# The gain row of the memory norm: broadcast by TensorE over 128 cleared rows in place of one row, and eight idle products in place of four

## The chip, the cores and the metric

One core of one Trainium2 chip runs the whole kernel. The metric is the device time of one execution in microseconds (us); lower is better. The time shown for a kernel is the median of its runs.

## What is computed

One block of a transformer with 256 tokens and a model width of 2048, in float32. In the reference, cut to what matters here:

```
def rms_norm(x, g):
    y = x * lax.rsqrt(jnp.mean(x * x, axis=-1, keepdims=True) + EPS)
    return y * g

xn  = rms_norm(x, norm_mix_g);  z = xn @ w_in            # 2048 -> some 9,700 columns
h   = x + (gated differential attention and sparse attention of z) @ w_out
kv  = rms_norm(mem, norm_mem_g) @ w_xkv                  # mem: 256 x 2048, w_xkv: 2048 x 1024
h   = h + cross_attention(rms_norm(h, norm_x_g) @ w_xq, kv) @ w_xo
h   = h + peer_ffn(rms_norm(h, norm_ffn_g))              # gathers rows of U and V by a top-k
out = rms_norm(h, norm_final_g)
```

The change concerns the very first step, `norm_mem_g` in `rms_norm(mem, norm_mem_g)`. The last step, `peer_ffn`, picks 8 x 16 rows of each of two tables for each token and is the bulk of the kernel's memory traffic.

## The kernel before

The kernel is one program of five instruction streams (TensorE, VectorE, ScalarE, GpSimd, SyncE), written by hand in the order in which each engine runs it; semaphores stand between them. Nothing plans it at run time. Products of weights are done as three products of split halves (`hi` and `lo`, lines 772 to 774). A weight tile of 2048 x 512 comes in 8 pieces (`PIECES`) through a ring of four buffers (`wraw`); ScalarE copies a piece to its high half (`hi`, line 1363), VectorE subtracts to get the low half (`lo`, line 1814) and TensorE multiplies it (`part`).

**The order at the start.** The first tile is `w_xkv` on the memory.

- GpSimd builds the identity `ident` and some masks (lines 540 to 554), then issues small transfers.
- SyncE issues, in turn, quarters of `mem` (line 415) and the pieces of `w_xkv` (line 426). A piece beyond the ring's four waits until VectorE has split the piece that held its buffer.
- ScalarE issues the load of `norm_mem_g`, 2048 numbers, to partition 0 of the tile `gmem` (line 1369); then it waits for the constants, and does one small activation (`warm`, line 1371), which brings a load of the function table. Then come the piece copies and, between them, the copies of transposed memory out of the PSUM banks (line 1376).
- VectorE writes a row of ones into `tmp3[0:1, 0:128]` (line 1781), then the small constants `inv` and `lamb` (lines 1783, 1784). Then, for each quarter q of the columns, `mem_gain(q)` (line 1835) multiplies two blocks of 128 memory rows by the gains in PSUM bank 4 + q and writes `mng`. Its instructions are in the order `mem_gain(0)`, `lo(-3)`, two `evac_lo` (line 1823), `mem_gain(1)`, `lo(-2)`, two `evac_lo`, `lo(-1)`, `mem_gain(2)`, `lo(0)`, `mem_gain(3)`.
- TensorE runs eight idle products of `ident` (`keep_warm(8)`, line 800), whose result nobody reads, while the data comes. Then it waits for the ones and the gain row, and broadcasts the gain row over the partitions: four products of a stationary 1 x 128 row of ones with a moving 1 x 512 quarter of `gmem` (line 807). Then it transposes the first quarter of `mng` (line 750), runs `keep_warm(4, 0)`, and starts `part` 0.

A float32 product shows in the profile as two MATMUL records: the four products of line 807 are 8 records, eight idle products are 16, the eight transposes of a quarter are 8.

After `part` 0 TensorE transposes the second quarter, and does `part` 1; before `part` 2 it waits for `lo(-1)`. After the projections and attention come the routing and the gathers of `peer_ffn` (lines 620 and 629), whose rows VectorE (L2331) and TensorE (L1243) use.

Of the kernel before, what the change touches and what calls it, by code (L numbers as in the profile page):

```python
# [37 lines left out]
P = 128  # L38
# [4 lines left out]
NW = 512  # L43
# [119 lines left out]
def block_program(nc, x, mem, positions, norm_mix_g, w_in, lq1, lk1, lq2, lk2, subln_g, cmp_pos, ck1, ck2,  # L163
# [3 lines left out]
    with ctx:  # L167
        def sb(name, shape, dt=F32):
            return ctx.enter_context(nc.sbuf_tensor(name, shape, dt))

        def sem(name):
            return ctx.enter_context(nc.semaphore(name))
# [41 lines left out]
        gmem, gmix, square_a = (big[:, n * D:(n + 1) * D] for n in (1, 2, 3))  # L214
# [77 lines left out]
        tmp3 = sb("tmp3", [P, 3 * N_DK])  # L292
# [35 lines left out]
        B = [psum[:, n * NW:(n + 1) * NW] for n in range(8)]  # L328
# [2 lines left out]


        mem_landed = [sem(f"mem_landed{q}") for q in range(4)]
        gmem_landed, gmem_ready, ones_ready = sem("gmem_landed"), sem("gmem_ready"), sem("ones_ready")
        x_landed = [sem(f"x_landed{q}") for q in range(4)]
        gmix_landed = [sem(f"gmix_landed{q}") for q in range(4)]
        small_landed, w1_landed, gx_landed, h_landed = map(sem, ("small_landed", "w1_landed", "gx_landed", "h_landed"))
# [398 lines left out]
        def _(pe):  # L736
# [55 lines left out]
            def quarter_transposes(base, src, first, q):  # L792
                for c in range(C):
                    pe.wait_ge(xn_done, first + 2 * q + c + 1)
                    transposes(base + 2 * q + c, [(src[c][:, (4 * q + t) * P:(4 * q + t + 1) * P], t * P) for t in range(4)])

            def keep_warm(count, bank=7):

                for _ in range(count):
                    nc.tensor.matmul(B[bank][:, 0:P], ident[:, :], ident[:, :], start=True, stop=True)  # L800
# [3 lines left out]
            pe.wait_ge(ones_ready, 1)  # L804
            pe.wait_ge(gmem_landed, 16)
            for q in range(4):
                nc.tensor.matmul(B[4 + q], tmp3[0:1, 0:P], gmem[0:1, q * NW:(q + 1) * NW], start=True, stop=True).then_inc(gmem_ready, 1)
            quarter_transposes(G_MEM, mng, N_MEM, 0)
            keep_warm(4, 0)
            for n in range(PIECES):  # L810
                if n % 2 == 0:
                    quarter_evacuated(G_MEM, n // 2)
# [40 lines left out]
            for t in range(2):  # L853
                pe.wait_ge(blk_ready, t + 1)
                for l in range(CMP_LEN // 2):
                    last = nc.tensor.matmul(B[5 + t][:, 0:60], w1[:, t, l, :], blk[:, t, l, :, :].rearrange("p g n -> p (g n)"),
                                            start=(l == 0), stop=(l == CMP_LEN // 2 - 1))
# [44 lines left out]
            with pe.Fori(0, N_G) as g:  # L902
                for j in range(2):
# [60 lines left out]
                    for c in range(C):  # L964
                        for t in range(2):
# [3 lines left out]
                                                    start=True, stop=True)  # L969
# [356 lines left out]
            for p in range(EVENS):  # L1326
                last_landed(pe, 2 * p)
                pe.wait_ge(diag_ready, (UNITS - 1) * 16 + (p + 1))
                for n in range(4) if p < EVENS - 1 else (2, 3):
                    last = nc.tensor.matmul(B[n], diag[:, p % RING, :], last_slot(2 * p)[:, n * NW:(n + 1) * NW],  # L1330
                                            start=False, stop=(p == (EVENS - 2 if n < 2 else EVENS - 1)))
# [4 lines left out]
        def _(act):  # L1336
# [28 lines left out]
            def next_cols(n, cols, following):  # L1365

                return cols if n + AHEAD < PIECES else following

            nc.scalar.dma_start(gmem[0:1, :], norm_mem_g[0].rearrange("(o d) -> o d", o=1)).then_inc(gmem_landed, 16)
            act.wait_ge(consts_ready, 1)  # L1370
            A(warm[:, :], ident[:, 0:1], ACT.Square)
# [395 lines left out]
        def _(dve):  # L1767
            V = nc.vector
# [9 lines left out]
            dve.sem_inc(dot_done, RING)  # L1778
            dve.sem_inc(v_used, RING)

            V.memset(tmp3[0:1, 0:P], 1.0).then_inc(ones_ready, 1)
            for i in range(ROPE_HALF):
                V.memset(inv[:, i:i + 1], ROPE_INV[i])
            link(V.memset(lamb[:, :], 0.0))
# [686 lines left out]
```

## Time and profile before

| | |
|---|---|
| median of 3 runs | 2157.5 us (2157.24 to 2157.95) |
| own time of the profiled execution | 2159.91 us |
| its span, first to last instruction | 2158.2 us |
| mean granted TensorE clock | 0.995 |
| TensorE products busy | 1865.3 us, 86% of the span |
| VectorE busy | 1291.1 us, 60% |
| ScalarE busy | 585.2 us, 27% |
| GpSimd busy | 718.3 us, 33% |

A busy share is an average over stages with different limits, so it does not say what a change in the first microseconds is worth. The granted clock is given as a share of TensorE's full 2.4 GHz: 1.00 is 2.4 GHz, 0.50 is 1.2 GHz. Busy intervals of consecutive products overlap in the records, so the time from one start to the next, or the length of a run of equal products, tells more than the mean duration of one.

### The profile page before, as it was taken

How to read it: one execution, taken by the hardware profiler on the slowest of the kernel's cores; microseconds unless marked ns; L12 is line 12 of the kernel's file. 1: busy time of each engine (PE TensorE's matmuls, PEld its weight loads, DVE VectorE, ACT ScalarE, POOL GpSimd, SP SyncE). 2: the span in 40 equal slices, each digit the busy share in tenths (PEclk: the TensorE clock that was granted, in tenths of full speed). 3: DMA queues.
4: the chain of work that ended last, by engine and by line, in shares of the span. 5: the costliest groups of instructions: out<-in, count | busy, mean ns of one | idle time of the engine just before them, and what ended most of it. 6: DMA issues, size and time to landing. Idle time of an engine off the chain costs nothing.

```text
span 2158.2 us, 22196 instructions
## 1 busy us (share of the span) xinstructions
PE 1865.3 (86%) x6551; PEld 1110.0 (51%) x6551; DVE 1291.1 (60%) x2180; ACT 585.2 (27%) x1064; POOL 718.3 (33%) x624
## 2 busy tenths in 40 slices
PE   9999999999999999999977777777777777777777
PEld 7888888888888786544422222222222222222222
DVE  6554557788766546776356556556556556556444
ACT  5544445555544443111111111111111101111101
POOL 2000010010000002755455445445455545545542
PEclk9999999999999999999999999999999999999999
DMA  8667753444456678999999999999999999999997
GB/s 281 186 176 212 223 155 103 132 126 126 136 174 236 191 238 308 400 411 398 421 422 421 421 422 421 422 422 422 422 422 422 422 422 422 422 422 422 421 421 327
DMA packets 164611, 699.85 MB, mean 324 GB/s; under 512 B 15633, under 2 KB 25905, under 8 KB 98257
## 3 DMA queue, kind: packets, MB, share of 16 engines
q0 software_dynamic: 74176, 537.35, 60.2%
q1 hardware_dynamic: 90384, 161.89, 24.1%
q8 instruction: 24, 0.39, 0.1%
q14 instruction: 25, 0.20, 0.0%
q10 hardware_dynamic: 2, 0.01, 0.0%
HBM read 697.10 MB, written 2.10 MB: 324 GB/s over the span
## 4 chain that ended last, share of the span: by engine, by line
PE 54%; DMA 39%; issue 4%; DVE 1%; POOL 1%; ACT 0%; POOLq 0%; DVEq 0%; ACTq 0%
DMA v_ring<-in_peer_v_dram,idx_v 33%; PE banks L1243 10%; PE banks L772 10%; PE banks L774 10%; PE banks L773 10%; DMA big<-in_peer_u_dram,idx_u 6%; PE banks L1212 4%; PE banks L750 1%; PE banks L894 1%; PE banks L1133 1%; DVE big L2331 1%; PE banks L878 1%; PE banks L885 1%; POOL v_ring L629 1%; PE banks L1180 1%
## 5 line engine op out<-in xcount | busy, mean ns | idle before, releaser
L1243 PE MATMUL banks<-v_ring,kxT 128*128 128x512 f32 x1920 | 883.0, 604 | 270.1 <-DMA v_ring<-in_peer_v_dram,idx_v 268.9
L2331 DVE SCALAR_TENSOR_TENSOR big<-big,xn 128x2048 f32<-128x2048 f32 x256 | 586.8, 2292 | 418.6 <-DMA big<-in_peer_u_dram,idx_u 411.1
L1243 PEld LDWEIGHTS banks<-v_ring,kxT 128*128 128x128 f32 x1920 | 347.5, 190 | 803.0 <-ACT kxT L1718 394.8
L620 POOL DMA_INDIRECT big<-in_peer_u_dram,idx_u x256 | 361.3, 1411 | 206.3 <-DVE big L2331 103.8
L629 POOL DMA_INDIRECT v_ring<-in_peer_v_dram,idx_v x240 | 284.0, 1183 | 412.5 <-PE banks L1243 369.2
L1814 DVE TENSOR_TENSOR ws<-wraw,ws 128x1024 fp32r<-128x1024 f32 (+1 forms) x248 | 294.9, 1195 | 189.0 <-ACT ws L1363 186.1
L1718 ACT ACTIVATE kxT<-ident,ga 128x128 f32<-128x128 f32 x240 | 95.4, 401 | 955.4 <-PE banks L1243 952.8
L1363 ACT ACTIVATE ws<-wraw 128x1024 fp32r<-128x1024 f32 (+1 forms) x248 | 254.5, 1032 | 220.5 <-PE banks L774 201.6
L772 PE MATMUL banks<-ws,xr 128*128 128x512 f32 x736 | 295.3, 401 | 0.9 <-DVE h L2105 0.9
L774 PE MATMUL banks<-ws,xr 128*128 128x512 f32 x736 | 288.3, 392 | 0.0
L773 PE MATMUL banks<-ws,xr 128*128 128x512 f32 x736 | 287.6, 391 | 0.0
L772 PEld LDWEIGHTS banks<-ws,xr 128*128 128x128 f32 x736 | 139.3, 189 | 32.6 <-DVE ws L1814 2.3
L774 PEld LDWEIGHTS banks<-ws,xr 128*128 128x128 f32 x736 | 138.6, 188 | 30.2
L773 PEld LDWEIGHTS banks<-ws,xr 128*128 128x128 f32 x736 | 139.0, 189 | 26.8
L572 POOL TENSOR_TENSOR rstd<-msq,nhalf 128x1 f32<-128x1 f32 x9 | 6.2, 703 | 307.3 <-DVE msq L1801 218.3
L609 POOL TENSOR_TENSOR ms<-ms,nhalf 128x2 f32<-128x2 f32 x8 | 5.5, 691 | 229.1 <-DVE ms L2004 229.1
L772 PE MATMUL banks<-ws,orr 128*128 128x512 f32 x192 | 76.4, 398 | 0.4 <-DVE ws L1814 0.3
L774 PE MATMUL banks<-ws,orr 128*128 128x512 f32 x192 | 74.9, 390 | 0.0
L773 PE MATMUL banks<-ws,orr 128*128 128x512 f32 x192 | 74.9, 390 | 0.0
L583 POOL COPY att<-big 128x256 f32<-128x256 f32 x8 | 5.8, 768 | 194.5 <-DVEq L1946 194.5
L1488 ACT ACTIVATE att<-att,nmx 128x128 f32<-128x128 f32 (+1 forms) x96 | 42.8, 447 | 57.4 <-DVE nmx L1971 57.4
L2338 DVE TENSOR_TENSOR ga<-act_u,gw 128x16 f32<-128x16 f32 x16 | 2.8, 175 | 86.8 <-ACT act_u L1712 86.8
(316 smaller groups left out, 1517.4 us busy)
## 6 DMA issues: line engine op xcount, KB each, us to landing
wraw<-in_w_in_dram SPq DMA_DIRECT2D x152, 512.0 KB, 3.7
wraw<-in_w_out_dram SPq DMA_DIRECT2D x32, 512.0 KB, 4.1
wraw<-in_w_xkv_dram SPq DMA_DIRECT2D x16, 512.0 KB, 7.0
wraw<-in_w_branch_da_dram SPq DMA_DIRECT2D x16, 512.0 KB, 3.8
wraw<-in_w_branch_nsa_dram SPq DMA_DIRECT2D x16, 512.0 KB, 4.2
wq<-in_peer_wq_dram SPq DMA_DIRECT2D x10, 512.0 KB, 13.0
wraw<-in_w_xq_dram SPq DMA_DIRECT2D x8, 512.0 KB, 3.7
wb<-in_peer_wq_dram SPq DMA_DIRECT2D x8, 512.0 KB, 7.0
```

What stands on the lines that cost most here:

```text
L620: nc.gpsimd.indirect_dma_start(u_ring[:, r, :], None, peer_u[0], bass.IndirectOffsetOnAxis(ap=idx_u[par][:, j:j + 1], axis=0)).then_inc(u_ ...
L629: nc.gpsimd.indirect_dma_start(v_ring[:, r, :], None, peer_v[0], bass.IndirectOffsetOnAxis(ap=idx_v[par][:, j:j + 1], axis=0)).then_inc(v_ ...
L772: nc.tensor.matmul(dst, hi, w_h, start=(n == first and k == 0), stop=False)
L773: nc.tensor.matmul(dst, hi, w_l, start=False, stop=False)
L774: last = nc.tensor.matmul(dst, lo, w_h, start=False, stop=(n == final and k == KS - 1))
L1212: last = nc.tensor.matmul(B[c], xf[:, n * KS + k, c * P:(c + 1) * P], raw_pieces[raw_slot(g)][:, k, :], start=(n == 0 and k == 0), stop=(n ...
L1243: last = nc.tensor.matmul(V_BANKS[c][n], diag[:, r, :], v_ring[:, r, n * NW:(n + 1) * NW], start=(first and j == 0), stop=(final and j == ...
L1363: A(ws[:, q % WR, 0, :, 0:cols], wraw[:, q % WR, :, 0:cols], ACT.Copy).then_inc(w_hi, 1)
L1488: last = A(Pr[x][:, u % 2, m * nk:(m + 1) * nk], Sc[x][:, u % 2, m * nk:(m + 1) * nk], ACT.Exp, bias=nmx[:, u % 2, m:m + 1], accum_out=sum ...
L1718: A(diag[:, j % RING, :], ident[:, :], ACT.Copy, scale=ga[:, par, j:j + 1]).then_inc(diag_ready, 1)
L1814: V.tensor_tensor(ws[:, q % WR, 1, :, 0:cols], wraw[:, q % WR, :, 0:cols], ws[:, q % WR, 0, :, 0:cols].bitcast(F32), ALU.subtract).then_in ...
L2331: V.scalar_tensor_tensor(out=u_ring[:, r, :], in0=u_ring[:, r, :], scalar=1.0, in1=xn3[:, par, :], op0=ALU.mult, op1=ALU.mult, accum_out=d ...
```

## The change

Three things change. VectorE clears the whole tile `gmem`, 128 partitions x 2048 numbers, as its first instruction, and fills the ones on all 128 partitions. ScalarE waits for the clearing before it issues the load of the gain row into partition 0. TensorE's four broadcasting products take 128 rows, of which 127 are zero in the moving operand, where they took one. And the idle products behind the first quarter's transposes become eight.

```
-        gmem_landed, gmem_ready, ones_ready = sem("gmem_landed"), sem("gmem_ready"), sem("ones_ready")
+        gmem_clear, gmem_landed, gmem_ready, ones_ready = map(sem, ("gmem_clear", "gmem_landed", "gmem_ready", "ones_ready"))
...
             pe.wait_ge(ones_ready, 1)
             pe.wait_ge(gmem_landed, 16)
             for q in range(4):
-                nc.tensor.matmul(B[4 + q], tmp3[0:1, 0:P], gmem[0:1, q * NW:(q + 1) * NW], start=True, stop=True).then_inc(gmem_ready, 1)
+                nc.tensor.matmul(B[4 + q], tmp3[:, 0:P], gmem[:, q * NW:(q + 1) * NW], start=True, stop=True).then_inc(gmem_ready, 1)
             quarter_transposes(G_MEM, mng, N_MEM, 0)
-            keep_warm(4, 0)
+            keep_warm(8, 0)
...
+            act.wait_ge(gmem_clear, 1)
             nc.scalar.dma_start(gmem[0:1, :], norm_mem_g[0].rearrange("(o d) -> o d", o=1)).then_inc(gmem_landed, 16)
...
-            V.memset(tmp3[0:1, 0:P], 1.0).then_inc(ones_ready, 1)
+            V.memset(gmem, 0.0).then_inc(gmem_clear, 1)
+            V.memset(tmp3[:, 0:P], 1.0).then_inc(ones_ready, 1)
```

## Rows read from the trace of the kernel before

**Rows 1.** The page: chain that ended last, share of the span.

```profile
PE 54%; DMA 39%; issue 4%; DVE 1%; POOL 1%; ACT 0%; POOLq 0%; DVEq 0%; ACTq 0%
```

**Rows 2.** Timeline, first 23 us: start, length, instruction, idle before.

```profile
1.34 0.52 ACTq L1369 DMA_DIRECT2D big<-in_norm_mem_g_dram  x1
...
1.73 0.17 DVE L1781 MEMSET tmp<- 1x128 f32 x1 [1.73 <-PEq L2461]
...
1.90 1.28 ACT L1371 ACT_TABLE_LOAD   x1 [1.90 <-issue]
...
6.52 1.29 DVE L1835 TENSOR_TENSOR mng<-big,banks 128x512 f32<-128x512 f32 x2 [4.48 <-PE banks L807]
...
7.00 1.06 ACT L1363 ACTIVATE ws<-wraw 128x1024 fp32r<-128x1024 f32 x1 [3.60 <-DMA wraw<-in_w_xkv_dram]
...
8.08 1.23 DVE L1814 TENSOR_TENSOR ws<-wraw,ws 128x1024 fp32r<-128x1024 f32 x1 [0.28 <-ACT ws L1363]
...
11.78 0.69 DVE L1823 TENSOR_TENSOR orr<-banks,orr 128x512 fp32r<-128x512 f32 x1 [0.16 <-ACT orr L1376]
...
20.47 1.06 ACT L1363 ACTIVATE ws<-wraw 128x1024 fp32r<-128x1024 f32 x1 [1.46 <-DMA wraw<-in_w_xkv_dram]
...
22.77 1.22 DVE L1814 TENSOR_TENSOR ws<-wraw,ws 128x1024 fp32r<-128x1024 f32 x1
```

**Rows 3.** Chain that ended last, first 30 us: start, length, what.

```profile
5.33 3.89 PE banks L807 x8
9.22 1.90 PE banks L750 x8
11.11 1.36 PE banks L800 x8
12.57 0.47 PE banks L772
...
19.47 0.47 PE banks L772
...
28.82 0.87 PE banks L750 x8
```

**Rows 4.** Stretches: busy time of each engine, granted clock, DMA share, GB/s.

```profile
8.40:8.50 0.10, 0.10 (x2) 0.00 (x0) 0.10 (x1) 0.00 (x0) 0.10 (x2) 1.00 0.96 353
...
8.60:8.70 0.10, 0.10 (x1) 0.00 (x0) 0.10 (x1) 0.00 (x0) 0.10 (x1) 0.50 1.07 415
...
12.00:12.10 0.10, 0.10 (x3) 0.10 (x3) 0.10 (x1) 0.10 (x1) 0.00 (x0) 1.00 1.20 410
```

**Rows 5.** VectorE's clearings by shape, and its 2048-wide operation: busy us, mean ns.

```profile
L1936 DVE MEMSET att<- 128x128 f32 x1 | 0.2, 165 | 0.1
L1784 DVE MEMSET lamb<- 128x8 f32 x1 | 0.1, 65 | 0.0
...
L2331 DVE SCALAR_TENSOR_TENSOR big<-big,xn 128x2048 f32<-128x2048 f32 x256 | 586.8, 2292 | 418.6 <-DMA big<-in_peer_u_dram,idx_u 411.1 <-issue 2.9 <-DVE vmem L2214 2.1
```

**Rows 6.** DMA queue 10, the gain row's, in 4.1:4.2 and 4.5:4.6.

```profile
q10 hardware_dynamic: 1, 0.01, 25.8%
...
q10 hardware_dynamic: 1, 0.00, 0.6%
```

**Rows 7.** DMA issues of 0 to 12 us: KB each, median us to landing.

```profile
big<-in_nsa_cmp_pos_dram POOLq DMA_DIRECT2D x2, 8.0 KB, 5.2
```

**Rows 8.** Waits of TensorE's products from 12 to 900 us, the longest.

```profile
PE banks L750 <- ACT big L1477: 1.4, 1, 1.4
```

**Rows 9.** Chain that ended last, 318 to 335 us.

```profile
323.48 2.37 PE banks L750 x10
...
329.62 0.23 PE banks L772
```

**Rows 10.** Stretches of 320.5 to 325.5 us, columns as in rows 4.

```profile
320.50:322.50 2.00, 1.39 (x13) 1.04 (x12) 0.38 (x2) 1.05 (x6) 0.00 (x0) 1.00 1.00 333
322.50:325.50 3.00, 2.02 (x11) 2.05 (x11) 0.49 (x3) 2.87 (x6) 0.00 (x0) 0.51 0.15 56
```

## Prediction

> **What bounds the kernel now.** I read the page first. It shows TensorE busy for 86% of the span and a chain that is 54% TensorE and 39% DMA [rows 1]. The chain is one long serial story: projections and attention on TensorE for some 950 us, then the gathers of U and V, whose indices come out of the first part. Nothing in the second part can start before the first has ended, so a delay at the start reaches the end in full, unless a wait for data that arrives on its own clock swallows it. To look for such a wait I read the waits of TensorE's products from 12 to 900 us. The longest is one of 1.4 us for ScalarE [rows 8], whose work hangs on TensorE's own; no product there waits for a transfer. So TensorE is the pacer, and microseconds won or lost before the first `part` count once each.
>
> The first 20 us therefore need the timeline and the chain, read together. Eight idle products end at 5.33. At that moment the gain row is there already: the four broadcasts follow at once, 8 records in 3.89 us, then the eight transposes in 1.90 us, then `keep_warm(4, 0)`, 8 records in 1.36 us, and `part` 0 at 12.57 [rows 3]. What `part` 0 needs is the last low half of the transposed memory, which VectorE finishes at 11.78 + 0.69 = 12.47 [rows 2]. So there are two ropes from the transposes to `part` 0, one over ScalarE and VectorE, and one that is TensorE's own idle products; before, they end together. After `part` 0 the second quarter's transposes, ScalarE, VectorE and `part` 2 at 19.47 follow on this chain, each after the other, so it shifts as a block.
>
> The third view is the granted clock. It is 1.00 until 8.5, falls to 0.50 by 8.6, while the one-row broadcasts run back to back, and is 1.00 again at 12.0 [rows 4]. The eight transposes run in it: 1.90 us, where later ones take 0.87 us at the full clock [rows 3], which is 0.11 us a record.
>
> **The change part by part.**
>
> *Clearing `gmem`.* VectorE's first instruction now starts at 1.73 [rows 2] and clears 2048 numbers in each partition. No such clearing is in the trace. From below: 128x8 takes 65 ns and 128x128 takes 165 ns [rows 5], so 0.83 ns for each further number, and 0.17 + 1920 x 0.83 ns = 1.8 us. From above: VectorE's 128x2048 multiply-add takes 2.29 us [rows 5]. I take 2.1 us. It ends at 1.73 + 2.1 = 3.8.
>
> The Trainium skill (VectorE: DVE Perf Modes, Zero memsets can be issued as uint32) says that a clearing takes one cycle for each element whatever its type. At the page's 0.96 GHz that is an estimate of 2.13 us, and the sum would be the same within 0.1 us. The two short rows would make it 1.8 us; no row here has the long one.
>
> *The load of the gain row.* ScalarE issued it at 1.34 [rows 2]; now it goes out some 0.1 us after the clearing, at 3.95, 2.6 us later. Before, its data packet was on an engine in the slice of 4.1 and its last packet, the semaphore's, in the slice of 4.5 [rows 6]: 3.2 us from issue to landing. The nearest other load of the same size, GpSimd's of 8 KB that was issued between 3.4 and 4.9, took 5.2 us [rows 7]. These two are the bounds, landing at 7.15 or 9.15. The same instruction is the nearer row; but the DMA engines are at a share of about 1 by then [rows 4], so I take 3.55 us, landing at 7.5. Before, it landed at about 4.55 and had 0.8 us of cover under the idle products, which is used up. The broadcasts start at 7.5 in place of 5.33: **+2.2 us**, with TensorE idle.
>
> Behind the waiting load in ScalarE's queue stand the table load (1.28 us from 1.90) and one small activation; the table load now runs from 4.5 to 5.8, and ScalarE's next work was at 7.00, where it waited for a piece of weights [rows 2]. That wait hides it; without that cover it would cost the excess over 7.00. In VectorE's queue the ones, `inv` and `lamb` are 2.1 us late, and the next real work was at 6.52: nothing.
>
> *The broadcasts.* Columns set the length of a product, not rows: a transpose's record, with 128 rows and 128 columns, takes 0.11 us at the full clock, and four times that is the 0.43 us that a one-row record of 512 columns took while the clock was 1.00. So 8 take 3.45 us. Before they took 3.89 because the last ran into the fall of the clock [rows 3, 4]. If the clock stays: 7.5 + 3.45 = 10.95, **-0.44 us**. With one row in 128 at work the clock fell under them; with all rows in use the engine works as it does in every `part`, where the clock is full. I take it that it holds.
>
> *The transposes and what follows.* At the full clock 0.87 to 1.04 us in place of 1.90, ending at 11.95. ScalarE and VectorE then need about 1.6 us after the last transpose, as before 12.47 - 11.1 = 1.4 and some more since two copies now queue: data ready at 13.55. `keep_warm(8, 0)` is 16 records of 0.11 us at the full clock, 1.75 us, until 13.7; it is the longer rope by a little, and `part` 0 starts at 13.8. From the end of the broadcasts to `part` 0 that is 2.85 us in place of 12.57 - 9.22 = 3.35: **-0.5 us**. From below the doubled idle products cost nothing (if the data come later than they do), from above 8 records x 0.11 = 0.9 us.
>
> *Moved past queues.* VectorE's first `mem_gain` goes from 6.52 to some 8.7 and the first split from 8.08 to 10.0 [rows 2]. SyncE issues the fifth piece on that split, so 1.9 us later. That piece was copied at 20.47 after a wait of 1.46 us for it, and split only at 22.77, 1.2 us after it was copied [rows 2]. If its whole lateness came through, 0.7 us would be left beyond that cover, and everything else is 1.2 us later too: nothing. No GpSimd work waits for any of this.
>
> *Sum.* +2.2 - 0.44 - 0.5 = **+1.2 us**, at `part` 0 and, by the first part, at the end. The profiled execution took 2159.91 with a span of 2158.2; it would take 2161.1 and span 2159.4. It lies 2.4 us above the median of the runs, so the forecast goes by the median: 2157.5 + 1.2 = **2158.7 us**.
>
> **The rivals.**
>
> *A. The clock falls anyway.* Between 5.33 and 7.5 TensorE is now idle, where it was busy. In this trace a stretch in which it was busy for 1.39 of 2 us, to 322.5, was followed by a granted clock of 0.51 [rows 10]. If the clock falls at 8.56 and rises at 11.97 as before, 2.5 records of the broadcasts are done by 8.56, 4 more at 0.85 us by 11.97, the last 1.5 by 12.6, and `part` 0 follows 2.85 later, at 15.45: +2.9, **2160.4 us**. The same time would come if cleared rows counted for nothing and the change did not do what it says. For it: the gap. Against it: the products after it are dense. Chance 0.28, and my forecast 0.48.
>
> *B. The gain row lands early.* It can't land before its issue of 0.52 us has ended, at 4.45. If it lands by 5.33, the idle products still cover it, and only the two gains are left: -0.94, **2156.6 us**. That asks for a landing within 1.4 us of the issue, where the row of the load itself says 3.2 [rows 2, 6]. Chance 0.05. The Trainium skill (DMA: Bandwidth & Descriptors, its table of fixed and variable time) gives some 2.0 us as the fixed part of a transfer; by that estimate the load would land at 5.95 and the kernel take 2157.2. The trace of this load disagrees, with 3.2 us for 8 KB.
>
> *C. The other half-clock stretch moves.* From 322.6 to 329.4 the clock is half [rows 9, 10]: ten transposes of 128 columns take 2.37 us where 1.1 would do, and nine products take 325.85 to 329.62, 3.8 us for 9 x 0.23 = 2.1. That is 3 us on the chain. A shift of 1.2 us may move the sparse work before it so that the clock doesn't fall: 2158.7 - 3.0 = **2155.7 us**; or a stretch of this kind may appear elsewhere and cost as much, 2161.7. For it: the fall isn't tied to an instruction of the program. Against it: the runs of before lie within 0.7 us of each other. Chance 0.09 for the first, 0.04 for the second.
>
> *D. Slower by over 0.2%.* The gain row lands as late as the upper bound, 9.15 or later, and the clock has fallen by then: 3.3 records by 11.97 and 4.7 at 0.43, broadcasts done at 14.0, `part` 0 at 16.9: +4.3, **2161.8 us**. If the clock rose only after them, 8 x 0.85 us, +6.3. It decides from a landing at about 9.1 on. The 3.2 us row speaks against it. Chance 0.06.
>
> **How the numbers follow.** A difference of 0.2%, 4.3 us, is about what a measurement of this kernel can tell from no change. The range takes in the forecast with its bounds (clearing 1.8 to 2.3, landing from 3.2 us), A, B and the first C, and ends just below D: 2155.6 to 2161.6. Only D and the tail of C end over +0.2%, and nothing but C with B together comes near -0.2%: same 0.92, slower 0.06, faster 0.02.
>
> **What the profile would show.** VectorE's clearing at 1.73 for about 2.1 us; the gain row's issue at 3.9; the broadcasts at 7.5 as 8 records of 0.43 us; the clock 1.00 at 8.6 to 12, the transposes in about 1.0 us and `keep_warm` in 1.75; `part` 0 at 13.8 and `part` 2 about 1.2 us later than 19.47, at 20.7; from there on everything late by the same. A clock of 0.50 in that stretch is A. Broadcasts at 5.4 are B, at 9.1 or later D. The forecast is wrong in its base if the shift at `part` 2 is not the shift at the end, which a look at the stretch of 320 to 330 us would show first.

## The result and the profile after

| | |
|---|---|
| kernel after | 2163.12 us median of 20 runs (2159.97 to 2164.27) |
| kernel before, run beside it | 2159.28 us median of 20 runs (2156.88 to 2162.59) |
| ratio | 1.0014, 95% interval 1.0008 to 1.0020 |
| span of the profiled execution after | 2162.1 us |

The kernel after is 1.7 to 4.3 us slower, 3.0 us at the ratio and 3.8 us by the two medians. (Below, a difference in us between two kernels goes by the ratio.) The 3.0 us are less than the 0.2% that I took as the limit of the measurement, and only the upper end of the interval reaches it, so "no change" by that bound held; but the size was forecast at +1.2 us and the time lies above the range of 2155.6 to 2161.6. The middle of before has moved as well, from 2157.5 in three runs to 2159.28 in twenty: 1.8 of the 4.4 us by which the forecast of 2158.7 was missed are there, and 2.6 in the change.

The chain that ended last, in its first 25 us, of the kernel after; it answers to [rows 3] (start, length, what):

```profile
2.14 1.78 DVE big L1782
3.93 4.71 DMA big<-in_norm_mem_g_dram
8.78 5.80 PE banks L807 x8
14.58 0.87 PE banks L750 x8
15.45 1.79 PE banks L800 x16
17.24 0.30 PE banks L772
...
23.97 0.47 PE banks L772
```

The chain now runs over the clearing and the load, both off it before. The broadcasts start at 8.78 and take 5.80 us. From their end to `part` 0 it is 2.66 us, where the kernel before needed 3.35. `Part` 0 starts at 17.24 in place of 12.57, and `part` 2 at 23.97 in place of 19.47 [rows 3], 4.50 us later.

The timeline of the kernel after, for the instructions that are new or moved (compare [rows 2]):

```profile
1.59 3.78 PE L800 MATMUL banks<-ident 128*128 128x128 f32 x16 [1.59 <-POOL nhalf L543]
...
2.14 1.76 DVE L1782 MEMSET big<- 128x2048 f32 x1 [2.14 <-issue]
...
3.93 0.51 ACTq L1370 DMA_DIRECT2D big<-in_norm_mem_g_dram  x1
...
4.48 1.28 ACT L1372 ACT_TABLE_LOAD   x1 [4.48 <-DVE big L1782]
...
6.96 1.06 ACT L1363 ACTIVATE ws<-wraw 128x1024 fp32r<-128x1024 f32 x1 [0.98 <-DMA wraw<-in_w_xkv_dram]
...
8.78 5.80 PE L807 MATMUL banks<-big,tmp 128*128 128x512 f32 x8 [3.41 <-DMA big<-in_norm_mem_g_dram]
```

The last line is the loss: TensorE idle for 3.41 us, and 8 records of 512 columns in 5.80 us, 0.73 each on the average, where 0.43 is the full clock. In the trace the first four start 0.85 to 0.98 us apart and the last three take 0.43 each. The first line belongs to it: the idle products ahead of the gap, 16 records in 3.78 us, took 0.23 us each, where 0.11 is the full clock. So in this execution the clock did not fall in the gap; it had not risen yet, and rose during the broadcasts, at about 13 us. ScalarE's table load is later, but ends before the piece that ScalarE waits for; that cover held.

That the shift goes through the kernel as a block shows 320 us later. The chain of the kernel after there, against [rows 9]:

```profile
327.95 2.37 PE banks L750 x10
...
334.11 0.23 PE banks L772
```

The ten transposes begin 4.47 us later (323.48 before), the full pace returns 4.49 us later, and the half-clock stretch is still there with its 2.37 us. The same activation of ScalarE (line 1636, after 1637) starts at 898.90 before and at 903.44 after, 4.54 us later. The spans differ by 3.9 us at the end, so some 0.6 us of the shift are lost in the gathers.

### The profile page after: what moved, and what is told of

Its sections match the earlier page's. It is cut to its first block, busy times and chain, and to the rows that moved or that the text cites. A ratio compares the mean times of both kernels' runs of the same rounds, so it can differ in the third digit from the quotient of the medians.

```text
span 2162.1 us, 22213 instructions
## 1 busy us (share of the span) xinstructions
PE 1866.0 (86%) x6559; PEld 1109.4 (51%) x6559; DVE 1292.3 (60%) x2181; ACT 585.1 (27%) x1064; POOL 717.8 (33%) x624
## 4 chain that ended last, share of the span: by engine, by line
PE 54%; DMA 38%; issue 4%; DVE 2%; POOL 1%; ACT 0%; POOLq 0%; DVEq 0%; ACTq 0%
DMA v_ring<-in_peer_v_dram,idx_v 32%; PE banks L1243 11%; PE banks L772 10%; PE banks L774 10%; PE banks L773 10%; DMA big<-in_peer_u_dram,idx_u 6%; PE banks L1212 4%; PE banks L750 1%; PE banks L894 1%; PE banks L1133 1%; DVE big L2333 1%; PE banks L878 1%; PE banks L885 1%; POOL v_ring L629 1%; PE banks L1180 1%
## 5 line engine op out<-in xcount | busy, mean ns | idle before, releaser
L620 POOL DMA_INDIRECT big<-in_peer_u_dram,idx_u x256 | 354.5, 1385 | 211.3 <-DVE big L2333 109.4
L629 POOL DMA_INDIRECT v_ring<-in_peer_v_dram,idx_v x240 | 288.4, 1202 | 407.6 <-PE banks L1243 366.6
## 6 DMA issues: line engine op xcount, KB each, us to landing
wq<-in_peer_wq_dram SPq DMA_DIRECT2D x10, 512.0 KB, 12.6
```

The source lines that it names most:

```text
L620: nc.gpsimd.indirect_dma_start(u_ring[:, r, :], None, peer_u[0], bass.IndirectOffsetOnAxis(ap=idx_u[par][:, j:j + 1], axis=0)).then_inc(u_ ...
L629: nc.gpsimd.indirect_dma_start(v_ring[:, r, :], None, peer_v[0], bass.IndirectOffsetOnAxis(ap=idx_v[par][:, j:j + 1], axis=0)).then_inc(v_ ...
```

## The experiments

In a first series of four kernels each was timed beside the kernel before.

**The late load alone.** The clearing and the wait, on the kernel before.

```
+            act.wait_ge(gmem_clear, 1)
             nc.scalar.dma_start(gmem[0:1, :], ...).then_inc(gmem_landed, 16)
...
+            V.memset(gmem, 0.0).then_inc(gmem_clear, 1)
             V.memset(tmp3[0:1, 0:P], 1.0).then_inc(ones_ready, 1)
```

> The kernel before with only the clearing of the gain tile and the wait of the load for it; one-row products and four idle products stay. Theory (the late load is the loss, and the 128 rows bring nothing back because TensorE has stood idle and is at half pace when the row lands): the load goes out at about 3.9 and lands at about 8.6 as in the kernel after, the 8 records of the broadcasts take 5.5 to 6.9 us from 8.8, part 2 starts 4.5 to 6 us later than in the kernel before, and the time is 3 to 6 us longer. Rival (the 128-row products themselves are slower than the one-row products): the broadcasts take 3.5 to 3.9 us from 8.8 as before, part 2 starts some 3.5 us later, and the time is about 2 us less than that of the kernel after.

Measured: 2165.54 us, ratio 1.0025 (1.0015 to 1.0036), 5.4 us over before and the longest of all the kernels here. The chain of this kernel:

```profile
3.94 4.86 DMA big<-in_norm_mem_g_dram
...
8.93 7.16 PE banks L807 x8
16.10 1.90 PE banks L750 x8
18.00 1.71 PE banks L800 x8
19.70 0.52 PE banks L772
```

Here all 8 records run at half pace, 7.16 us or 0.9 each, and the transposes and idle products after them as well. The load lands as late as in the kernel after, so between these two profiles the 128 rows win 2.5 us at `part` 0 (17.24 against 19.70), and the late load loses more than that. The theory held in direction and was too small: the broadcasts took 7.16 us where I gave at most 6.9, and `part` 2 starts at 27.2, 7.7 us later than in the first profile of before, where I gave 4.5 to 6. The rival, that the 128-row products are slower in themselves, fell: one-row products were slower here.

**The 128 rows alone.** The row loads at once to a spare row; the products read the cleared tile, so this kernel leaves the memory's gain out and its keys and values are zero. Four idle products. Against the kernel after:

```
-            act.wait_ge(gmem_clear, 1)
-            nc.scalar.dma_start(gmem[0:1, :], ...)
+            nc.scalar.dma_start(square_a[0:1, :], ...)
...
             pe.wait_ge(gmem_landed, 16)
+            pe.wait_ge(gmem_clear, 1)
...
-            keep_warm(8, 0)
+            keep_warm(4, 0)
```

> The 128-row products and the clearing without the late load: the gain row is loaded at once to a spare row that nobody reads, and the products read the cleared tile, so the memory's keys and values come out as zero; four idle products. Theory (rows decide the clock under the broadcasts, the load's lateness is the whole loss): the broadcasts start at 5.4, take 3.45 us, the granted clock stays 1.00 over them and the transposes, which take 0.9 to 1.0 us; part 0 starts at 11.4 to 11.8 in place of 12.57, and the time is 0.8 to 1.2 us shorter than before, which is at the edge of what can be measured. Rival (cleared rows count for nothing, the clock falls as before): the clock is 0.50 from about 8.6 and part 0 starts at 12.5 or later.

Measured: 2157.58 us, ratio 0.9988 (0.9979 to 0.9997), 2.6 us faster than before. Its chain:

```profile
5.38 4.26 PE banks L808 x8
9.64 0.45 PE banks L750 x4
...
12.13 0.47 PE banks L772
```

The theory held in direction: with the row there in time, cleared rows do count, the transposes are at the full clock, and `part` 0 starts at 12.13, later than the 11.4 to 11.8 that I gave. Two more things missed. The broadcasts took 4.26 us, not 3.45: the idle products ran at half pace here too, and so did the first two records of the broadcasts, so the clock rose under them. And the time gained 2.6 us where this start is only 0.44 us earlier than the 12.57 of the first profile of before. Neither profile stands for its kernel as a whole: the profiled execution here took 2159.65 us, the second longest of eleven (2154.86 to 2159.76), and of before there are starts much later than 12.57, as a second profile shows below.

**A bridge over the gap.** The kernel after with eighteen idle products ahead of the broadcasts in place of eight.

```
-            keep_warm(8)
+            keep_warm(18)
             pe.wait_ge(ones_ready, 1)
```

> The kernel after with eighteen idle products ahead of the broadcasts in place of eight, so that TensorE is busy until the gain row lands. Theory (the broadcasts run at half pace because TensorE was idle before them): the 8 records take 3.4 to 3.9 us in place of 5.8, part 2 starts 1.5 to 2.4 us earlier than in the kernel after, and the time is about 2 us shorter than that of the kernel after, still 1.5 to 3 us longer than before. Rival (the half pace comes from the 128 rows or from the busy DMA queues): the broadcasts take 5.5 us or more again.

Measured: 2160.10 us, ratio 1.0002 (0.9993 to 1.0011). The chain:

```profile
3.94 4.74 DMA big<-in_norm_mem_g_dram
8.81 3.67 PE banks L807 x8
12.48 0.87 PE banks L750 x8
13.36 1.79 PE banks L800 x16
15.14 0.30 PE banks L772
```

The load is as late as in the kernel after, but the broadcasts take 3.67 us, 2.13 us less. In this execution too the idle products began at half pace; with ten more of them TensorE was busy until 8.65, the last of them ran at full pace, and the broadcasts behind them as well. So the half pace was the price of the idle time before the broadcasts, whether the clock falls in it or only fails to rise. `Part` 2 started at 21.85, 2.1 us earlier than in the kernel after. The kernel comes out 0.4 us over before (-1.5 to +2.4), which is less than the 1.5 to 3 us that I gave.

**Four idle products again.**

```
-            keep_warm(8, 0)
+            keep_warm(4, 0)
```

> The kernel after with four idle products behind the transposes in place of eight. In the kernel after the 16 records took 1.8 us and ended at 17.24, where part 0 started; the low halves were ready at 16.98. Theory: without them part 0 starts at about 17.05 in an execution like that one, 0.2 to 0.3 us earlier, and the time is the same within the spread. Rival (the idle products keep the clock up for part 0): part 0's products run at 0.43 us pitch in place of 0.23, and part 2 starts later by 1 us or more.

Measured: 2163.34 us, ratio 1.0017 (1.0008 to 1.0026), the same as the kernel after. In its profile it is 2.49 us from the end of the broadcasts (15.36) to `part` 0 (17.85), where eight gave 2.66: behind a full clock the doubled idle products cost 0.17 us. Nothing of the rival shows. This execution also shows the clock in the gap, in stretches of 1 us (columns as in [rows 4]; the clock is the third number from the end):

```profile
6.00:7.00 1.00, 0.00 (x0) 0.00 (x0) 0.00 (x0) 0.07 (x1) 1.00 (x3) 1.00 1.06 410
7.00:8.00 1.00, 0.00 (x0) 0.00 (x0) 0.00 (x0) 0.99 (x1) 1.00 (x3) 0.98 1.04 393
8.00:9.00 1.00, 0.37 (x1) 0.40 (x2) 0.00 (x0) 0.00 (x0) 1.00 (x3) 0.50 1.05 386
9.00:10.00 1.00, 1.00 (x2) 0.43 (x2) 0.00 (x0) 0.00 (x0) 1.00 (x3) 0.50 1.04 363
```

It was full (the last of the idle products took 0.11 us each), and fell to 0.50 at about 8 with TensorE idle since 5.0, and the broadcasts ran under it: 6.73 us. So the kernel after starts in two ways, with a clock that has not risen before the gap, as in its first profile, and with one that has risen and falls in it, as here.

A second series of four was run beside the kernel before again.

**The kernel before, once more.** No edit.

> The kernel before, once more, for a second profile of it. Theory (the moment at which TensorE's clock rises is not tied to the program, so executions differ at the start): the broadcasts' 8 records start near 5.4 and take between 3.45 and 6.9 us, other than the 3.89 of the first profile, with part 0 between 12.2 and 16. Rival (the start repeats from execution to execution): 3.9 us, and part 0 at 12.6.

Measured: 2162.68 us in its one run. The chain:

```profile
5.37 7.12 PE banks L807 x8
12.49 1.90 PE banks L750 x8
14.39 1.71 PE banks L800 x8
16.09 0.52 PE banks L772
...
23.63 0.47 PE banks L772
```

This is the same program as in [rows 3], and `part` 0 starts 3.52 us later, `part` 2 4.16 us later: 7.12 us for the broadcasts and 16.09 for `part` 0 are just above what the theory gave. The broadcasts run at half pace throughout. The granted clock of the same execution reads otherwise (columns as in [rows 4]):

```profile
5.40:8.50 3.10, 3.10 (x4) 1.39 (x5) 0.99 (x2) 1.06 (x1) 3.10 (x7) 1.00 1.06 406
9.00:12.00 3.00, 3.00 (x5) 0.87 (x3) 0.94 (x1) 0.00 (x0) 2.08 (x4) 1.00 1.06 348
```

It reads 1.00, while eight records of 512 columns take 7.12 us. The view shows full speed as long as the trace holds no change; the idle products at 1.6 to 5.3 also read 1.00 at 0.23 us a record, twice the 0.11 of the full clock. At the start of a trace the pace of equal products tells the clock, not this column.

**Eight idle products in the kernel before**, `keep_warm(4, 0)` made `keep_warm(8, 0)`.

> The kernel before with eight idle products behind the first quarter's transposes in place of four, and nothing else. Theory (the idle products are the longer rope at the half clock only): behind transposes at half pace the 16 records would take 1.4 to 3.4 us in place of 1.36, part 0 starts 0.2 to 1.7 us later than in an execution of before with the same clock, and the time is 0 to 1.5 us longer. Rival (they raise the clock earlier and pay for themselves): no difference or up to 1 us less.

Measured: 2163.07 us, ratio 1.0008 (0.9999 to 1.0017). In its profile they stood in the way, at half pace:

```profile
12.49 1.90 PE banks L750 x8
14.39 3.12 PE banks L800 x16
```

3.12 us where four took 1.71 in the execution above with the same start: `part` 0 starts at 17.51 against 16.09, 1.4 us later. But most of that comes back. There the first products of `part` 0 took 0.43 us each, at half pace; here they take 0.23 from the first on, and `part` 2 starts at 24.15 against 23.63. So this edit costs 0.17 us behind a full clock and, between these two profiles, 0.5 us behind a half one. The rival (the idle products raise the clock earlier and pay for themselves) was right for the larger part. The time is 1.7 us over before (-0.2 to +3.7); the interval just reaches no difference.

**One broadcast behind the transposes**, in the kernel before.

```
-            for q in range(4):
+            for q in range(3):
                 nc.tensor.matmul(B[4 + q], tmp3[0:1, 0:P], gmem[0:1, ...])
             quarter_transposes(G_MEM, mng, N_MEM, 0)
+            for q in range(3, 4):
+                nc.tensor.matmul(B[4 + q], tmp3[0:1, 0:P], gmem[0:1, ...])
             keep_warm(4, 0)
```

> The kernel before with the fourth broadcast moved behind the first quarter's transposes; the load, the one-row products and the four idle products stay. Theory (TensorE is the pacer from the broadcasts to part 0): the transposes start one broadcast, 0.86 us, earlier at the full clock or 1.7 us at half, and part 0 with them unless the fourth broadcast, which now stands among the idle products, makes TensorE the longer rope: part 0 at about 12.4 to 12.6 after 0.86 + 1.4 us behind the transposes, no more than 0.5 us gained. Rival: the move helps in full, 0.9 to 1.7 us.

Measured: 2161.49 us, ratio 1.0005 (0.9996 to 1.0015). No gain: in its profile the transposes start at 10.78, 1.7 us earlier than the 12.49 of the same kind of start, but the fourth broadcast (2.00 us) and the idle products (2.01 us) follow at half pace and `part` 0 waits for them until 16.69. The 12.4 to 12.6 that I gave was for an execution at the full clock, which this was not.

**The load at half time.** The kernel of the 128 rows alone, with the clearing in two halves and the load behind the first. Again the memory's gain is left out.

```
-            V.memset(gmem, 0.0).then_inc(gmem_clear, 1)
+            V.memset(gmem[:, 0:1024], 0.0).then_inc(gmem_clear, 1)
+            V.memset(gmem[:, 1024:2048], 0.0).then_inc(gmem_clear, 1)
...
+            act.wait_ge(gmem_clear, 1)
             nc.scalar.dma_start(square_a[0:1, :], ...)
...
-            pe.wait_ge(gmem_clear, 1)
+            pe.wait_ge(gmem_clear, 2)
```

> The kernel of the 128-row products on the cleared tile, with the clearing in two halves and the load of the spare row waiting for the first half only: the load goes out at about 3.0, between the 1.34 of before and the 3.93 of after. The products read the cleared tile, so the memory's keys and values are zero. Theory (a later issue meets fuller queues, so each microsecond of lateness costs more than one): it lands 3.8 to 4.4 us after its issue, at 6.8 to 7.4, between the 3.2 us of before and the 4.7 us of after, and TensorE stands idle for 1.4 to 2 us. Rival (the flight is a constant 4.7 us when the load is issued behind any clearing, or 3.2 us as before): landing at 7.7 or at 6.2.

Measured: 2161.45 us, ratio 1.0003 (0.9994 to 1.0012). The load was issued at 2.87, its last packet was in the slice of 7.7, and the broadcasts started at 8.30. That is 4.9 us of flight to the last packet: outside what the theory gave, and nearer to the rival's constant, but not equal to it either, since the kernel after, 1.06 us later in issue, had its last packet only 0.4 us later, in the slice of 8.1, 4.2 us after its issue. Half the clearing bought back 0.48 us of 3.4.

The third series asks what makes the flight long, and whether the 128 rows can be had without it.

**Fewer bytes ahead of the load.** The kernel after, with SyncE's second quarter of memory and what follows it held until the clearing is done.

```
+                        if n == 2:
+                            sp.wait_ge(gmem_clear, 1)
                         for q in {0: (0,), 2: (1,), 4: (2, 3)}[n]:
                             mem_quarter(q)
```

> The kernel after, with SyncE's second quarter of memory and all its later transfers held back until the gain tile is cleared, so that fewer bytes stand in the DMA queues when the gain row is issued at 3.93. Theory (the longer flight is the queue ahead of the load): it lands some 3.2 us after its issue, at 7.1 to 7.4, as in the kernel before, the broadcasts start 1.2 to 1.5 us earlier than at 8.78, and the time is about 1 us less than that of the kernel after, if the held transfers are not late themselves. Rival (the flight depends on when it is issued, not on what is ahead): landing at 8.1 and more, and broadcasts at 8.6 or later.

Measured: 2161.59 us, ratio 1.0009 (1.0000 to 1.0018). The issue is at 3.94 as in the kernel after, and the row lands earlier. In its chain:

```profile
3.94 3.99 DMA big<-in_norm_mem_g_dram
8.06 5.32 PE banks L809 x8
```

The semaphore's packet of DMA queue 10 was in the slice of 7.2 in place of 8.1, 3.3 us after the issue, near the 3.2 of before. By the chain the flight is 3.99 us, where it was 4.71 in the kernel after and 4.55 to 4.92 in the four other profiles with an issue at 3.94. So what is ahead of the load lengthens its flight, by 0.6 to 0.9 us. It isn't only how many transfers that are: at half time four of SyncE's were ahead and a fifth went out with it, and the packet took 4.9 us, more than the 4.2 behind six in the kernel after. The broadcasts started 0.72 us earlier, less than the 0.9 us by which the packet did and less than the 1.2 to 1.5 I gave. The kernel is 1.1 us faster than the kernel after by the two ratios, as the theory had it, but that lies within their intervals. The Trainium skill (DMA: Bandwidth & Descriptors, Queues, rings and completion order) says that a DMA engine takes turns between its queues, a packet at a time. By that rule a load with a queue of its own waits for turns, and not for all that was issued before it; this run agrees with a wait for what is ahead, and does not tell how it is shared out.

**The copied row.** The row loads at once to a spare row, the tile is cleared meanwhile, VectorE copies the row over in quarters. Four idle products. Against the kernel after:

```
-            act.wait_ge(gmem_clear, 1)
-            nc.scalar.dma_start(gmem[0:1, :], ...)
+            nc.scalar.dma_start(square_a[0:1, :], ...)
...
-            pe.wait_ge(gmem_landed, 16)
             for q in range(4):
+                pe.wait_ge(gmem_clear, q + 2)
...
+            dve.wait_ge(gmem_clear, 1)
+            dve.wait_ge(gmem_landed, 16)
+            for q in range(4):
+                V.tensor_copy(gmem[0:1, q * NW:(q + 1) * NW], square_a[0:1, ...]).then_inc(gmem_clear, 1)
```

> The 128-row products without the late load: the gain row is loaded at once to a spare row, the tile is cleared meanwhile, and VectorE copies the row over in four quarters as soon as both are there; four idle products. Theory (only the late load made the change a loss): the copies of 0.4 to 0.6 us each start at 4.6 to 4.8, the broadcasts start at 5.4, part 0 starts at 12.1 to 13.0 in any execution, in place of 12.57 or 16.09 before, and the time is 1 to 3 us shorter than before. Rival (the copies on VectorE and their semaphores cost what the clock gives): broadcasts from 6.5 or later, and no gain.

Measured: 2157.89 us (2156.91 to 2159.19 in 11 runs), ratio 0.9991 (0.9981 to 1.0000): 1.9 us less than before by the ratio and 0.8 by the medians. The interval just reaches no difference, so a gain over before is likely and not shown; over the kernel after the gain is clear. Beside the one that leaves the gain out, it is the only kernel here that comes out below both. The timeline of it:

```profile
1.34 0.52 ACTq L1369 DMA_DIRECT2D big<-in_norm_mem_g_dram  x1
...
4.39 1.43 DVE L1789 COPY big<-big 1x512 f32<-1x512 f32 x4 [0.21 <-DMA big<-in_norm_mem_g_dram]
...
8.91 1.04 PE L750 MATMUL banks<-ident,mng 128*128 128x128 f32 x8
```

The four copies take 1.43 us in the shadow of the idle products and of the first broadcast, the broadcasts run from 5.37 for 3.70 us, and `part` 0 starts at 11.57, earlier than the 12.1 to 13.0 that I gave. None of its eleven runs lies above 2159.19, while 11 of the 27 runs of before beside it lie above 2161.3: the late start of before does not appear.

**More idle products at the start**, `keep_warm(12)` for `keep_warm(8)` in the kernel before.

> The kernel before with twelve idle products ahead of the broadcasts in place of eight. Theory (in about half of the executions the clock has not risen when the eight idle products end at 5.3, and then the one-row products never raise it): the idle products end between 6.2 and 7.2 with the clock full, the broadcasts take 3.5 to 4.5 us, part 0 starts between 13.2 and 15, and the slow kind of execution is gone; the time is 0 to 1.5 us less than before. Rival (the one-row products let it fall anyway within the broadcasts, and the extra idle products are paid on top): the time is the same as before or up to 1 us more.

Measured: 2160.13 us (2158.99 to 2162.95), ratio 1.0004 (0.9995 to 1.0013). In its profile the idle products end at 6.07, the last of them at full pace, so the clock has risen. But it falls again during the broadcasts, which take 4.92 us, more than the theory's 4.5, and the transposes take 1.90 us again; `part` 0 at 14.60. The profiled execution, 2162.44 us, is the second longest of the eleven, so the late kind is not gone either. No gain, as in the rival.

**The kernel after, once more.** No edit.

> The kernel after, once more, for a second profile of it. Theory (the kernel after has no execution as good as the good ones of before, since the gap before the broadcasts costs the clock in any case): the 8 records of the broadcasts start at 8.6 to 8.8 and take 5 us or more, part 0 between 16.5 and 18. Rival: an execution with broadcasts of 3.5 us, part 0 at 14.9.

Measured: 2163.53 us in its one run. Broadcasts from 8.99 for 6.58 us, `part` 0 at 18.23, both a little later than I gave. The last idle products ran at full pace, and the clock was 0.50 from 8 to 14.8: it fell in the gap, as in the profile with four idle products. So both kinds of start of the kernel after are late.

## Why the prediction failed

**What the miss adds up from.** In the profile after, the broadcasts start at 8.78 where I had 7.5 (1.28 us), they take 5.80 us where I had 3.45 (2.35 us), and from their end to `part` 0 it is 2.66 us where I had 2.85 (-0.19 us). Together that is 3.44 us: `part` 0 at 17.24 in place of 13.8. The first two are steps of the prediction that failed. A third, the reading of before, hides a part of it in the measured time.

**What held.** The first part is TensorE's and a shift at `part` 2 goes through: 4.50 us at `part` 2, 4.47 us at 328, though 3.9 at the end. The clearing took 1.76 us, as the two short rows had it (1.8) and not the 2.1 that I took; the other estimate there, of 2.13 us, was too long as well. It ended at 3.90 for a forecast of 3.8, because it started 0.4 us later than the instruction that it displaced. The load's issue was at 3.93 (3.95). The table load hid. From the broadcasts to `part` 0 it was 2.66 us (2.85), with transposes at the full clock and doubled idle products that cost 0.17 us (bounds 0 and 0.9). That the kernel stayed within 0.2% is in part luck: the idle time and the broadcasts cost 3.6 us more than I had, and it held because before itself is often late.

**The first step that failed: the landing.** I took 3.55 us from issue to landing, near the row of the same instruction. The chain shows 4.71, and with the wait the broadcasts started 3.4 us later where I had 2.2. Two things are in it. The flight to the last packet grew from 3.2 us before to 4.2 (the slice of 8.1). The experiment with fewer bytes ahead shows what that hangs on, though not the rule: the row of before was of a load with at most two of SyncE's transfers in front of it (issued at 0.81 and 1.31), and by 3.9 there are six. And I took the packet for the landing. TensorE starts 0.6 to 0.9 us after the slice of that packet in three profiles in which it waits for the row: 8.1 and 8.78 in the kernel after, 7.2 and 8.06 with fewer bytes ahead, 7.7 and 8.30 at half time. Before, the idle products hid this stretch. The upper bound, GpSimd's load of the same period (5.2 us), was the better guide for a load issued in that period. This term was 1.3 us too small.

**The second: "if the clock stays ... I take it that it holds".** There was no full clock to hold. The broadcasts took 5.80 and 6.58 us in the two profiles, in place of 3.45: 2.4 to 3.1 us more. In the first the clock had not risen when the gap began; in the second, and in the profile with four idle products, it had risen and fell in the gap at 8. Rival A had the place, and its reason, the gap, was right for both: the bridge brings them to 3.67 us. Its other reason, that cleared rows might count for nothing, is refuted by the 128 rows alone. A's sum of 2.9 us was made with the early landing; with broadcasts from 8.78 the same working gives 4.1 us at `part` 0, which is near rival D (4.3), whose deciding point of 9.1 was not reached. I gave the two together 0.34; the case lies between them.

**The third: the base.** The one-row products of before were read from one profile, in which they ran at full pace until 8.5. They do so in only a part of the executions. That profile gave a hint that I did not read. Its eight idle products, in the chain of before:

```profile
1.60 3.72 PE banks L800 x16
```

That is 0.23 us a record, half pace, although the granted clock reads 1.00. So the clock rose only just before the broadcasts, and where it rises later they run at half pace from the start. In the last series the 27 runs of before fall into 16 between 2157.0 and 2159.5 us and 11 between 2161.3 and 2162.8, with none between. In the three other sets of runs of before there are such heaps too, but with 2 of 20, 5 of 30 and 2 of 27 runs between them, and the 2159.91 us of the first profile lies between them as well. The two profiles have `part` 2 at 19.47 and 23.63. That they stand for the two heaps is argued, and one thing speaks for it. An early half pace that the trace does not record leaves the mean granted clock of a run higher (0.998 in the second profile, 0.995 in the first); in the last series it is 0.997 or more in 10 of the 11 long runs and in 2 of the 16 short ones; in the first and second series the split is less clean, 12 of 25 and 3 of 25. The mean of before at `part` 2 is then 19.47 + 11/27 x 4.16 = 21.2, and with the 8 of 20 runs over 2160.5 us beside the kernel after it comes out the same. The profiles of after, 23.97 and 24.95, have a mean of 24.5. The difference of 3.3 us, an estimate from four profiles, lies inside the measured 1.7 to 4.3; taking the first profile of before alone would have given 4.5 to 5.5. So before is worse than I thought, and the loss smaller than its first profile makes it. The copied row fits: `part` 2 at 18.45 against 21.2 is 2.7 us, and 1.9 was measured.

**Rivals B and C.** B is refuted: the row never landed early. C is another matter. In the two profiles that the result rests on, the other half-clock stretch is the same: ten transposes took 2.37 us before and after. But its length is not tied to the program either. Here are the chains of the load at half time, of before once more, and of the first profile of before (there the transposes start at 323.48 [rows 9]), at the transposes and at the same eight products behind them:

```profile
327.05 1.28 PE banks L750 x10
331.11 0.86 PE banks L879 x8
...
327.75 1.83 PE banks L750 x10
333.40 0.85 PE banks L878 x8
...
330.31 0.86 PE banks L878 x8
```

The load at half time comes to this place 3.57 us later than the first profile of before and leaves it 0.80 us later: the clock stayed full, and 2.8 us are won, near the 3 us that I had priced. The kernel before, once more, arrives 4.27 us later and leaves 3.09 later, and at the end its span is only 2.5 us longer. So C is a real source of spread, up to 2.8 us, in any single execution, and a profile's time cannot be read as the effect of its start alone. I had said that the fall is not tied to an instruction, and then gave the first form of it 0.09 because three runs agreed.

**What stays open.** What decides whether the clock rises before the broadcasts of before begin was not found; the program is the same. Nor was it found what decides the length of the stretch at 323 us. How the flight of the load depends on its issue is known at three points only (1.34, 2.87 and 3.93), and the order of 3.2, 4.9 and 4.2 us to the last packet is not explained.

## What to carry to other kernels

Before making a small load wait for an operation of the same size, ask what will be ahead of it in the DMA queues by then: here 2.6 us of waiting became 3.4 us of idle TensorE, and the idle time then cost the pace of the products behind it. Count the landing from the wait that it ends, and not from the last packet. If a tile must be cleared and then partly loaded, load beside it and copy: 1.43 us of copies in the shadow, in place of a load in series. And profile a kernel twice before building on a start-up whose pace depends on a clock that has yet to rise; one profile can show the better of two starts. Compare profiles at a fixed place near the change (here `part` 2), since a stretch 300 us later moved by 2.8 us by itself.

## What the runs showed of the hardware

- One-row products did not bring the clock up: 8 records of 512 columns back to back stayed at 0.9 us each in two kernels (7.16 and 7.12 us), and the transposes behind them ran at half pace too. Where the clock was full when they began, it fell under them, in both profiles that show this (3.89 and 4.92 us). With 128 rows, 127 of them zero, the records reached 0.43 us before the broadcasts ended in every profile (3.70 to 6.73 us for the 8), and behind a bridge they had it from the start (3.67 us).
- The granted clock in the profile's stretches reads 1.00 from the start of a trace until its first recorded change, also where the pace of the products is half (the kernel after to 13 us, the kernel before, once more, to 16).
- A clearing of 128 x 2048 float32 on VectorE took 1.76 us, 0.86 ns for a number in each partition; one of 128 x 1024 took 0.91 us. A copy of 1 x 512 took 0.36 us.
